# Prompt recurrence: V and the decayed keys are transposed inside the gate unit's matmuls

## The edit

V is transposed after the second k tile of the gate unit and the decayed keys after the sixth. As the gate's accumulator holds banks 0 to 2 then, the keys go to banks 6 and 7, and their sample part into the free columns of bank 5, once VectorE has copied V's sample part out of that bank. The state products move from banks 0 and 1 to 6 and 7, and the scores change places in banks 2 and 3, so that tile 0 uses bank 3 and only tile 1 waits for the evicted gate. The wait for both copies stays ahead of tile 0.

```diff
--- before.py
+++ after.py
@@ -1767,8 +1767,8 @@
                 v.tensor_copy(h_vtok[0:TS, NT, :], bank(5, 0, P, rows=TS))
                 dve.drain().then_inc(hvk_copied, 1)
                 dve.wait_ge(hvk_tr, 2 * h + 2)
-                v.tensor_copy(h_kdtok[:, 0:NT, :].rearrange("p a b -> p (a b)"), psum[:, 0:L])
-                v.tensor_copy(h_kdtok[0:TS, NT, :], bank(2, 0, P, rows=TS))
+                v.tensor_copy(h_kdtok[:, 0:NT, :].rearrange("p a b -> p (a b)"), psum[:, 3072:3072 + L])
+                v.tensor_copy(h_kdtok[0:TS, NT, :], bank(5, P, 2 * P, rows=TS))
                 dve.drain().then_inc(hvk_copied, 1)
                 v.tensor_tensor(kd_by_b, h_kdtok[0:TS, NT, :].unsqueeze(1).broadcast_to([TS, NB, DK]),
                                 batch_mask[:, :].unsqueeze(2).broadcast_to([TS, NB, DK]), ALU.mult)
@@ -1778,13 +1778,13 @@
                     if t >= 2:
                         dve.wait_ge(ho_ready, (NT + 1) * h + t - 1)
                     past_waits(dve, "dve")
-                    v.copy_predicated(a_mask[t % 2], tile_mask[:, :].bitcast(I32), bank(2 + t % 2, 0, P))\
+                    v.copy_predicated(a_mask[t % 2], tile_mask[:, :].bitcast(I32), bank(3 - t % 2, 0, P))\
                         .then_inc(a_masked, 1)
                     dve.wait_ge(ds_ready, NT * h + t + 1)
                     if t >= 3:
                         dve.wait_ge(ho_ready, (NT + 1) * h + t - 2)
                     v.scalar_tensor_tensor(states[(t + 1) % 4], states[t % 4], tile_decay[:, t:t + 1],
-                                           bank(t % 2, 0, P), ALU.mult, ALU.add).then_inc(s_ready, 1)
+                                           bank(6 + t % 2, 0, P), ALU.mult, ALU.add).then_inc(s_ready, 1)
                     dve.wait_ge(s_ready, NT * h + t + 1)
                 dve.wait_ge(a_ready, (NT + 1) * h + NT + 1)
                 past_waits(dve, "dve")
@@ -2363,27 +2363,47 @@
 
             pe.wait_ge(pool_zeroed, 4)
             def head(h, first=False):
-                for j in range(2 if first else 1, 4):
+                for j in range(2 if first else 1, 3):
                     n, slot, _ = number(U_HG, 4, h, j)
                     project(pe, n, slot)
-                pe.wait_ge(acc_read, 4 * h + (U_HG + 3))
-                for t in range(NT):
-                    tr(psum[:, 1536 + P * t:1536 + P * t + P], hV[:, P * t:P * t + P], ident[:, :])
-                tr(bank(5, 0, P, rows=TS), hV[:, L:T], ident[:, :]).then_inc(hvk_tr, 1)
-                pe.wait_ge(acc_read, 4 * h + (U_HG + 4))
-                pe.wait_ge(hg_ops, 3 * h + 2)
-                for t in range(NT):
-                    tr(psum[:, P * t:P * t + P], kE[:, P * t:P * t + P], ident[:, :])
-                tr(bank(2, 0, P, rows=TS), hK[:, L:T], ident[:, :]).then_inc(hvk_tr, 1)
+
+                def values_transposed():
+                    pe.wait_ge(acc_read, 4 * h + (U_HG + 3))
+                    for t in range(NT):
+                        tr(psum[:, 1536 + P * t:1536 + P * t + P], hV[:, P * t:P * t + P], ident[:, :])
+                    tr(bank(5, 0, P, rows=TS), hV[:, L:T], ident[:, :]).then_inc(hvk_tr, 1)
+
+                def keys_transposed():
+                    pe.wait_ge(hg_ops, 3 * h + 2)
+                    if not first:
+                        pe.wait_ge(ho_mixed, 2 * h)
+                    for t in range(NT):
+                        tr(psum[:, 3072 + P * t:3072 + P * t + P], kE[:, P * t:P * t + P], ident[:, :])
+                    pe.wait_ge(hvk_copied, 2 * h + 1)
+                    past_waits(pe, "pe")
+                    tr(bank(5, P, 2 * P, rows=TS), hK[:, L:T], ident[:, :]).then_inc(hvk_tr, 1)
+
+                n, slot, _ = number(U_HG, 4, h, 3)
+                pe.wait_ge(w_lo_ready, n + 1)
+                pe.wait_ge(w_hi_ready, n + 1)
+                pe.wait_ge(acc_read, n - 1)
+                for k in range(KD):
+                    last = channel_tile(slot, slot, k)
+                    if k == 1:
+                        values_transposed()
+                    if k == 5:
+                        keys_transposed()
+                last.then_inc(unit_done, 1)
                 pe.wait_ge(hvk_copied, 2 * h + 2)
                 pe.wait_ge(hg_ops, 3 * h + 3)
                 past_waits(pe, "pe")
                 for t in range(NT + 1):
                     if t < NT:
-                        cols = slice(P * t, P * t + P)
+                        if t == 1:
+                            pe.wait_ge(acc_read, 4 * h + (U_HG + 4))
                         if t >= 2:
                             pe.wait_ge(a_masked, (NT + 1) * h + t - 1)
-                        out = bank(2 + t % 2, 0, P)
+                        out = bank(3 - t % 2, 0, P)
                         for j, later in enumerate((q_from0[:, t, :], q_from1[:, t, :], hQ[:, P * t + 96:P * t + P])):
                             rows = slice(HG_CHUNK * j, HG_CHUNK * j + HG_CHUNK)
                             mm(out[rows, HG_CHUNK * (j + 1):P], hK[:, P * t + HG_CHUNK * j:P * t + HG_CHUNK * (j + 1)], later,
@@ -2395,7 +2415,7 @@
                         last.then_inc(a_ready, 1)
                         if t >= 2:
                             pe.wait_ge(s_ready, NT * h + t - 1)
-                        mm(bank(t % 2, 0, P), h_kdtok[:, t, :], h_vtok[:, t, :], start=True, stop=True).then_inc(ds_ready, 1)
+                        mm(bank(6 + t % 2, 0, P), h_kdtok[:, t, :], h_vtok[:, t, :], start=True, stop=True).then_inc(ds_ready, 1)
                     e = t - 1
                     if e >= 0:
                         pe.wait_ge(a_masked, (NT + 1) * h + e + 1)
```

## The computation

```python
def step(S, inp):
    qc, kc, vc, gc = inp                      # one chunk of 32 tokens
    b = jnp.cumsum(gc, axis=1)
    qt = qc * jnp.exp(b)
    kt = kc * jnp.exp(-b)
    a = jnp.where(causal, jnp.einsum('bthk,bshk->bhts', qt, kt), 0.0)
    o = jnp.einsum('bchk,bhkv->bchv', qt, S) + jnp.einsum('bhts,bshv->bthv', a, vc)
    bl = b[:, -1:]
    S = jnp.exp(bl[:, 0])[..., None] * S + jnp.einsum('bshk,bshv->bhkv', kc * jnp.exp(bl - b), vc)
    return S, o
...
o_h = rmsnorm(o_h, lw['hg_onorm']) * jax.nn.silu(hg.reshape(B, L, HG_HEADS, HG_DV))
```

## The kernel as it stood

| | |
|---|---|
| median of 3 executions | 1922.39 us (1921.6 to 1923.84) |
| profiled execution, its own time | 1923.12 us |
| its span in the trace | 1921.6 us |
| TensorE matmul busy | 1830.4 us, 95% of the span |
| VectorE / ScalarE / GpSimd busy | 55% / 41% / 13% |
| mean granted TensorE clock | 0.987 of full speed |
| chain that ended last | TensorE 86%, VectorE 4%, DMA 3% |

### Profiler output for the unedited kernel

How to read it: one execution, slowest core, us unless ns; L and a number is a source line. 1 busy time by engine, 2 the same in 40 slices (tenths; PEclk the granted TensorE clock), 3 DMA queues, 4 the chain that set the end, 5 groups by cost and what they waited for, 6 DMA issues and landing times.

```text
span 1921.6 us, 36540 instructions
## 1 busy us (share of the span) xinstructions
PE 1830.4 (95%) x14184; PEld 1652.7 (86%) x14184; DVE 1048.1 (55%) x1719; ACT 783.0 (41%) x1353; POOL 245.9 (13%) x387
## 2 busy tenths in 40 slices
PE   4999999789999999999999999999999999999997
PEld 2778878567898898888888779999999999999996
DVE  4654344553544443412111465777787878595967
ACT  4545445333332332211111334545455554545453
POOL 2221021233110111111110061000000020000001
PEclk9999999899999999999999999999999999999998
DMA  8111012496121122433332743342334363334333
GB/s 292 34 46 46 23 46 73 145 326 222 45 57 46 33 67 68 122 109 110 116 102 67 213 134 99 89 111 80 97 89 109 82 154 91 89 89 110 89 89 94
DMA packets 225687, 197.07 MB, mean 103 GB/s; under 512 B 11929, under 2 KB 198602, under 8 KB 224522
## 3 DMA queue, kind: packets, MB, share of 16 engines
q1 hardware_dynamic: 205776, 138.77, 24.8%
q0 software_dynamic: 16880, 50.61, 9.0%
q10 hardware_dynamic: 2890, 5.73, 0.8%
HBM read 176.01 MB, written 19.06 MB: 102 GB/s over the span
## 4 chain that ended last, share of the span: by engine, by line
PE 86%; DVE 4%; DMA 3%; issue 2%; ACT 2%; POOL 1%; PEld 1%; POOLq 0%; DVEq 0%; ACTq 0%; SPq 0%; PEldq 0%
PE psum L283 25%; PE psum L2600 20%; PE psum L2611 17%; PE psum L2479 5%; PE psum L2527 4%; PE psum L2230 2%; PE psum L2217 2%; PE psum L2291 1%; DMA work<-in_cache_k 1%; PE psum L2297 1%; PE psum L2452 1%; DMA work<-in_cache_v 1%; PE psum L2192 1%; PE psum L2193 1%; DMA mix<-in_x_prompt 1%
## 5 line engine op out<-in xcount | busy, mean ns | idle before, releaser
L2600 PE MATMUL psum<-h_hi,region_r 128*128 128x272 f32 x2048 | 344.1, 288 | 0.0
L2611 PE MATMUL psum<-region_r 128*128 128x272 f32 x2688 | 339.6, 288 | 0.6 <-DVE region_r L1994 0.3
L2611 PEld LDWEIGHTS psum<-region_r 128*128 128x128 f32 x2688 | 337.9, 188 | 1.5 <-DVE region_r L1994 0.6
L1951 DVE TENSOR_TENSOR region_r<-region,region_r 128x512 fp32r<-128x512 f32 x352 | 242.2, 690 | 153.0 <-ACT region_r L1345 150.7
L2600 PEld LDWEIGHTS psum<-h_hi,region_r 128*128 128x128 f32 x2048 | 291.3, 188 | 0.3 <-DVE region_r L1951 0.2
L1345 ACT ACTIVATE region_r<-region 128x512 fp32r<-128x512 f32 x352 | 220.5, 628 | 170.9 <-PE psum L2611 139.7
L283 PE MATMUL psum<-h_hi,w_hi 128*128 128x288 f32 (+1 forms) x1056 | 238.7, 334 | 1.8 <-issue 1.1
L283 PE MATMUL psum<-h_hi,w_lo 128*128 128x288 f32 (+1 forms) x1056 | 233.9, 330 | 0.0
L283 PE MATMUL psum<-h_lo,w_hi 128*128 128x288 f32 (+1 forms) x1056 | 233.8, 330 | 0.0
L2600 PE MATMUL psum<-h_lo,region_r 128*128 128x272 f32 x1024 | 211.9, 288 | 0.0
L283 PEld LDWEIGHTS psum<-h_hi,w_hi 128*128 128x128 f32 x1056 | 159.2, 188 | 26.7 <-issue 11.3
(11 more groups left out here) (390 smaller groups left out, 2525.0 us busy)
## 6 DMA issues: line engine op xcount, KB each, us to landing
region<-in_w_mlp_up SPq DMA_DIRECT2D x64, 512.0 KB, 5.4
region<-in_w_mlp_down SPq DMA_DIRECT2D x64, 512.0 KB, 5.2
w_raw<-in_w_in SPq DMA_DIRECT2D x44, 512.0 KB, 3.9
work<-in_cache_k SPq DMA_DIRECT2D x64, 256.0 KB, 5.8
work<-in_cache_v POOLq DMA_DIRECT2D x64, 256.0 KB, 4.9
work<-in_ada_w POOLq DMA_DIRECT2D x32, 512.0 KB, 4.4
work<-in_ada_w SPq DMA_DIRECT2D x8, 1024.0 KB, 18.1
out<-work POOLq DMA_DIRECT2D x12, 512.0 KB, 4.0
```

The lines of the kernel that those rows point to most:

```text
L1951: v.tensor_sub(ring_lo[n % RING], weight_of(n), ring_hi[n % RING].bitcast(F32)).then_inc(mw_lo, 1)
L2600: last = mm(outs[half], w[n % RING][:, k, :], m[:, 4 * part + k, at:at + H], start=(part == 0 and k == 0 and w is ring_hi and m is h_hi), ...
L2611: done = mm(job_bank(FIRST_BANK[q] + i), w[n % RING][:, k, :], m[k][:, at, :], start=(k == 0 and w is ring_hi and m is high), stop=(k == 3 ...
```

## On the chip

Run time went down by 0.58%.

| | before | after |
|---|---|---|
| median of 13 executions each | 1922.39 us (1917.03 to 1928.64) | 1912.01 us (1908.05 to 1919.45) |
| ratio, 95% interval | | 0.9942 [0.9929, 0.9955] |
| span of the profiled execution | 1921.6 us | 1908.8 us |
| TensorE matmul busy | 95% of the span | 96% of the span |
| mean granted TensorE clock | 0.987 | 0.990 |

The time fell by 10.4 us by the medians, and by 11.1 us (8.7 to 13.6) by the ratio; the two traces differ by 12.8 us. All of that difference arises in the recurrence. The first full unit ahead of head one starts at 476.41 us before and 476.49 us after. The transposes of the last head's output start at 754.23 and 741.48 us, and from there to the end both kernels take the same: 1153.6 and 1153.4 us to the start of the last transposes.

A forecast was written before the change was run, and what follows sets the result against it. TensorE, 95% busy, was taken to bound the kernel. Shorter waits of 6.4 to 7.6 us over four heads plus 0.6 us of spared clock gave 1914.8 us, range 1911.5 to 1918.5.

The forecast's parts named there:

- the wait is on the path and goes: Between gate unit and first masked product, TensorE stands still 0.26 and 1.79 us, with nothing else to do.
- VectorE has the room: VectorE is idle 6.73 us before the V copy, which ends near 579.6 us, ahead of key transposes at about 581.7.
- feared late copy: V's copy, behind the weight split, comes late; key transposes stall mid unit, clock falls: about 1925 us; chance of slower 0.03.
- waits' term: From gate unit to first masked product: 1.6 us saved a head, up to 1.9; 6.4 to 7.6 us for four.
- clock's term: Granted clock falls behind the stall in the first two heads, about 1.5 us each; shorter stall spares 0.6 us in all.

## Looking back

### Why the prediction had the right mechanism and too small a size

The main cause: TensorE no longer stands still between a head's gate unit and the first tile of its recurrence. Before, it transposed V and the decayed keys after the gate's last matmul and then waited 1.79 us for VectorE's copies. Now the transposes stand between the gate's k tiles, the copies run beside its matmuls, and the way from the gate's last matmul group to the scores, the transposes counted, fell from 4.39 to 2.05 us in the second head, and by 9.1 us over all four. With that wait went the low clock behind it, another 4.1 us in the two traces.

- **That the wait is on the path and goes: right.** TensorE is 95% busy, the four heads run one after the other, and the whole 12.8 us by which the traces differ arise between the start and the end of the recurrence. The stages behind it take the same time.
- **That VectorE has the room: right.** V's copies ended 2.2 us ahead of the key transposes, and no wait appeared in the gate unit. The feared late copy did not come.
- **The size of the waits' term failed: put at 6.4 to 7.6 us, it measured 8.9.** It had 1.6 us a head, up to 1.9. The transposes were counted with their ends, at 1.15 + 1.19 = 2.34 us a head; between matmuls they cost 2 x 0.98 = 1.96 us. From the gate's end to the first masked product it had 1.41 us for the gate's eviction and 0.78 us of scores, 2.19 us; measured were 2.00 us (581.35 to 583.35). And the wait of tile 1 for the evicted gate, 0.41 us, is nearly all given back, since VectorE's mask of tile 0 is done by then: from scores to sample products the third head, at full clock in both, takes 12.88 us in place of 12.81, and the four heads after take 51.23 us, where the kernel before with its last wait filled with matmuls, so that no clock fell, took 51.04. That makes 9.1 - 0.2 = 8.9 us.
- **The size of the clock's term failed too, in the traces by the most: put at 0.6 us, the falls cost 4.3.** The prediction saw the falls in heads one and two, put them at about 1.5 us each, and counted on a shorter stall sparing 0.6 us in all. But the stall ahead of tile 0 went whole, and the falls with it. With the wait filled by seven matmuls whose results nobody reads, and nothing else changed, the four recurrence stretches took 51.04 us in place of 55.37. Head one was given the price of head two, and its fall was the larger, 15.53 us in place of 12.73, against 14.35 and 12.89.
- **What the falls hang on: the time that TensorE stands still there, as far as eight traces show.** In order of the waits between the gate's last matmul and tile 0, in the second head of each trace: none (the change, whose 0.41 us wait comes after tile 0) 0 heads of 4; 0.47 us (the kernel before, its wait filled with matmuls) 0; 0.52 us (filled with transposes) 0; 0.75 us (the changed kernel with both groups of transposes after the gate unit, the last wait filled with matmuls) 0; 1.72 us (only the keys' transposes after the gate unit) 0; 2.05 us (before) 2; 2.47 us (both groups after it, nothing filled) 4; 3.35 us (before, with the keys copied twice) 4. With both groups after the gate unit, filling the last wait took the falls from 4 heads to 0. The length of the stretch without other matmuls, transposes counted with the waits, would order the eight kernels nearly as well: only the two with the same 4.39 us, before (2) and filled with transposes (0), speak against it. But transposes are not like standing still: in the sample attention of the trace before, the clock rose from 0.50 to 1.00 while TensorE did nothing but transposes. That the waiting brings the falls on is shown by this; a rule for when it does is not, with one trace of each kernel, and with two heads of four falling behind the same 1.96 to 2.06 us.
- **What stays open: the clock's share in the mean of many executions.** The timed change of 11.1 us (8.7 to 13.6) less 8.9 us for the waits leaves about 2 us. The kernel before with its wait filled gained 1.5 us (3.8 faster to 0.8 slower) with matmuls and 2.3 us (5.0 faster to 0.4 slower) with transposes, which fits, but neither is clear of zero. The 4.3 us of the trace are likely a heavy case of it. So of the 3.5 us by which the forecast of 7.6 us fell short of the timed change, about 1.9 us are the waits' term (7.0 us at the middle) and the rest, about 1.6 us and not clear of noise, the clock's.
- **Which part carries it.** V's transposes moved alone, with the keys still after the gate, gained 3.7 us (0.8 to 6.5). Both groups left after the gate but in the new banks lost 3.8 us (0.8 to 6.9): there the keys' last transpose waits 0.75 us for V's copy. So the banks serve the move and bring nothing themselves, and the larger part, 7 to 8 us, is the keys' move, which takes the last wait away.

### What to carry to other kernels

When two engines hand data back and forth once per stage (transpose, copy out, go on), put the transposes into the matmul run that precedes the stage, early enough that the copies end before it does, and find them banks that the running accumulator does not hold. Price such operations by the spacing of starts when they run among others, not by durations with their ends. And where the trace shows the granted clock fall behind a stall of TensorE, price the stall twice, by its length and by that clock, taking the clock from every instance in the trace, not from one.

### What the hardware showed that was not expected

- A small difference in waiting went with a large one in the clock: 1.72 us in one place gave no fall in four heads, 0.75 + 1.72 us in two places gave four, each costing 1.0 to 2.3 us of recurrence (13.81 to 15.15 us against 12.68 to 12.88).
- Transposes hold the clock and raise it: 14 transposes of the identity in the gap left it at 1.00 in four heads, as seven full-width matmuls did, and in the sample attention of the trace before it rose from 0.50 to 1.00 during 5.29 us of transposes alone (398.85 to 404.14 us).
- Nine transposes of 128 columns put between matmuls cost 0.98 us, about 0.11 us each, while each is listed with 0.27 us.
